# Convolution taps built per tile on VectorE, a partition-major GLU tile, four-tile y stores, and K/V outputs on ScalarE's queue

## The chip, the cores and the metric

One Trainium2 chip; the program runs on all 8 of its cores at once, each with its own tokens. Engines of a core: TensorE (PE), VectorE (DVE), ScalarE (ACT), GpSimd (POOL) and SyncE (SP); 16 DMA engines serve the queues of SP, ACT and POOL. The metric is the device time of the slowest core in microseconds (us). The kernel before takes 3317.89 us, the median of 3 runs (3315.07 to 3318.33).

## The reference

One layer of a hybrid decoder, width 2048, for 2 x 8192 prompt tokens and 128 x 4 sample tokens. Cut to what matters here:

```
n = rmsnorm(x); q, k, v, u, gl = split(n @ w_in)
ua, ub = split(u); u = ua * sigmoid(ub)            # GLU, 1024 channels
c  = depthwise_conv(u, 31 taps, causal) + b        # then layernorm, silu, @ w_conv_o
ya = sliding-window attention(q, k, v) with a sink, window 128, @ w_attn_o
h  = x + (sigmoid(g0) * ya + sigmoid(g1) * yc) @ w_out
y  = rmsnorm(h + relu(rmsnorm(h) @ w_up)^2 @ w_down)
```

Returned are y, the last 128 keys and values and the last 30 rows of u of each prompt, and the caches of the sample tokens moved on by 4.

## The kernel before, in words

Each core has 2048 prompt tokens (and 128 of halo before them) and 64 sample tokens, in three groups of 704, 704 and 640 + 64 columns (`GROUPS`). Channels lie on partitions, tokens on the free axis. Weights come as 128x4096 slabs, read as float32 and written as bfloat16, by GpSimd's DMA queue (`load_slab`) into a ring of five (`wsl`), so that four are on their way or waiting while one is used. `slab(after=...)` makes the next load wait for something else as well.

A group goes through `front` (keys, values, queries, attention, GLU, convolution), `gates` and `mlp`; the order of the work is the order in which the Python code records it, and every engine runs its own instructions in that order. `Prog.op` and `Prog.dma` add the waits: an operation waits for whoever last wrote or read what it touches. SBUF is tracked in pieces of 128 bytes, but **a DRAM tensor is one piece**: a copy into it waits until the one before it has landed, unless it is recorded with `merge=True`. All instructions are recorded in one helper, which is why the profile gives line 163 for everything. Small steps that fill gaps (attention units, the final scaling of the group before) are kept in the list `side` and taken one at a time by `step()` between groups of 16 matmuls.

The parts that the change touches:

- **GLU and convolution** (`glu`, `conv`, called in turn for channel tiles m = 0..7, `conv(m - 2)` after `glu(m)`). `glu(m)` makes u (`um`, 128 channels x L columns, L = 32 + the group's prompt columns). TensorE does the convolution as 8 x 4 matmuls per bank with 128 contraction rows: 4 shifts of 32 channels. For that u is written to DRAM (`ud`, ACT's queue) and copied back four times (`ush`, SP's queue), once per shift i, each into 32 partitions. `conv(6)` and `conv(7)` run out of `side` in `gates`, after the first and the fourth 16-matmul chunk.
- **Taps** (`cw`): a 128 x 1024 table per tile, a diagonal 32x32 block for each tap and quarter. `constants()` builds all eight on VectorE in group 0 (`cwst`), stores them to DRAM (`cwb`), and `glu` copies one back per tile.
- **y of the group before** (`final_tasks`): sixteen steps, each scales one 128 x 704 tile of H on VectorE and stores it (SP's queue). They are recorded at the start of the next group's `front`. gt, cw, ush (and in the last group um) lie over H.
- **ko, vo**: in the last group the last keys and values are staged in `kst` and `vst` and stored on SP's queue. Both lie over `rden[0]` and `rden[1]`, the denominators of the attention on VectorE. `vH` keeps the values that the next group needs.

Of the kernel before, what the change touches and what calls it, by code (L numbers as in the profile page):

```python
# [176 lines left out]
def build():  # L177
    nc = bass.Bass("TRN2", target_bir_lowering=False)
    es = ExitStack()
    with es:  # L180
# [27 lines left out]
        vso = dout("vso", [16, 124, 256])  # L208
        cso = dout("cso", [16, 26, 1024])

        cwb = nc.dram_tensor("cwb", [128, 8, 1024], BF16, kind="Internal").ap()

        ud = [nc.dram_tensor(f"ud{m}", [128, 32 + MT], BF16, kind="Internal").ap() for m in range(8)]

        P = Prog(nc, es)
        base = 16512
# [9 lines left out]
        def over(t, off, name, shape, dt):  # L226
            return P.sb(name, shape, dt, P.base[t.name] + off)
# [35 lines left out]
        gtH, cw, um, ush = [], [], [], []  # L263
        for i, last in enumerate((0, 1)):
            ng, nu = (QN, 672) if last else (384, 736)
            nq = 4 * (nu - 3) * 2
            nq = -(-nq // G) * G
            gtH.append([over(H, j * ng * 4, f"gt{i}{j}", [128, ng], F32) for j in range(2)])
            o = 2 * ng * 4
            cw.append([over(H, o + j * 2048, f"cw{i}{j}", [128, 4, 8, 32], BF16) for j in range(3)])  # L270
            o += 3 * 2048
            us = -(-nu * 2 // G) * G
            um.append([over(H if last else EX, j * us + (o if last else 0), f"um{i}{j}", [128, nu], BF16)
                       for j in range(2)])
            o += 2 * us if last else 0
            ush.append([over(H, o + j * nq, f"ush{i}{j}", [128, 4, nu - 3], BF16) for j in range(3)])
            assert o + 2 * nq <= 8 * HB
        tAH = over(H, 8 * HB, "tAH", [128, 4, MT], F32)
        tBH = over(H, 12 * HB, "tBH", [128, 4, MT], F32)
# [3 lines left out]
        tI = [over(X[2], i * 4096, f"tI{i}", [128, 4, 256], F32) for i in range(4)]  # L283
        xs = [over(t, o, f"xs{i}", [128, 16, n], F32)
              for i, (t, o, (_, n)) in enumerate(zip((H, H, H, X[1]), (0, 16384, 32768, 0), XCH))]
        cwst = over(X[2], 0, "cwst", [128, 8, 32, 32], BF16)
        ctap = over(X[2], 16384, "ctap", [128, 288], F32)
        wx = [over(X[0], i * 8192, f"wx{i}", [128, 4096], BF16) for i in range(3)]
        sqt = over(X[1], 0, "sqt", [128, 16, 128], F32)
        ylt = over(X[1], 8192, "ylt", [128, 16, 128], F32)  # L290
# [72 lines left out]
        def load_slab(after=()):  # L363
            k = loaded[0]
            if k >= len(order):
                return
            loaded[0] += 1
            s = slot(k)
            r = order[k] * 128
            P.dma("pool", wsl[s][:, :], wst[r:r + 128, :], f"d_w{s}", after=after)  # L370

        def slab(nk=16, load=True, after=()):
            k = nxt[0]
            nxt[0] += 1
            if k > 0 and load:
                load_slab(after)
            t = wsl[slot(k)]
            return t[:, :].rearrange("p (k c) -> p k c", k=nk)
# [37 lines left out]
        for q in range(4):  # L416
            P.dma("sp", xs[0][:, 4 * q:4 * q + 4, :], xp[0][:, 4 * q:4 * q + 4, :], f"d_x{q}")
        P.dma("sp", vec[:, :], vecs[:, :], "d_vec")
        P.dma("sp", ctap[:, :], cwd[:, :], "d_ct")
        P.op("dve", "memset", ap=onesf[:, :], constant=1.0 / D)  # L420
        P.op("dve", "memset", ap=onesb[:, :], constant=1.0)
        act(sq[:, 0:1], onesf[:, 0:1], AF.Sqrt)
# [41 lines left out]
        load_slab(after=[xs[2][:, 0, :]])  # L464
        first_load(3, [xs[2][:, 12, :]])
        load_slab()
        first_norm(0)

        def constants():
            P.op("dve", "tensor_scalar", out=hbg[:, :], in0=vec[:, V_BG:V_BG + 32], scalar1=0.5, scalar2=None,  # L470
                 op0=ALU.mult)
            P.op("dve", "tensor_scalar", out=vec[:, V_TP:V_TP + 248], in0=vec[:, V_TP:V_TP + 248], scalar1=0.5,
                 scalar2=None, op0=ALU.mult)
            act(esk[:, :], vec[:, V_SK:V_SK + 16], AF.Exp)
            for a in range(2):
                for hh in range(2):
                    hs = slice(hh * 64, hh * 64 + 64)
                    kv = 2 * a + hh
                    P.op("dve", "tensor_copy", out=esk2[hs, a, :], in_=esk[hs, kv * 4:kv * 4 + 4])
            for m in range(8):  # L480
                P.op("dve", "tensor_tensor", out=cwst[:, m, :, :],
                     in0=ctap[:, 32 * m:32 * m + 32].unsqueeze(2).broadcast_to([128, 32, 32]),
                     in1=ctap[:, 256:288].unsqueeze(1).broadcast_to([128, 32, 32]), op=ALU.mult)
            P.dma("sp", cwb[:, :, :], cwst[:, :, :, :].rearrange("p m t c -> p m (t c)"), "d_cwb")

        def loader(g, ring):
            R = len(ring)
# [41 lines left out]
        def final_tasks(g):  # L529
            M = gw[g][1]  # L530

            def fin():
                for c0, n in chunks_of(M):
                    rstd(LR, S2, c0, n)

            def out(k):
                stt(H[:, k, 0:M], H[:, k, 0:M], v1(V_GF + k), LR[:, 0:M], ALU.mult, ALU.mult)
                P.dma("sp", yo[g][:, k, :], H[:, k, 0:M], f"d_y{k}")

            return [fin] + [lambda k=k: out(k) for k in range(16)]  # L540

# [131 lines left out]
        def front(g):  # L673
# [21 lines left out]
            if not first:  # L695
                P.op("act", "copy", out=kT[:, :, 0:128], in_=kH[:, :, :])
                P.op("act", "copy", out=vtok[:, 0, :], in_=vH[:, :])
                side.extend(final_tasks(g - 1))
            ko0 = 128 - halo

# [20 lines left out]
            if first:  # L721
                wk = slab()
                keys(wk, *XCH[0])
                first_norm(1)
                keys(wk, *XCH[1])
                wv = slab(load=False)
                for t in range(4):
                    vals(wv, t)
                first_norm(2)
                load_slab()  # L730
                keys(wk, *XCH[2])
                vals(wv, 4)
                first_norm(3)
                keys(wk, *XCH[3])
                vals(wv, 5)
                vals(wv, 6)
                load_slab()
                constants()
            else:
                w = slab()  # L740
                for c0, n in chunks_of(W):
                    keys(w, c0, n)
                if last:
                    P.dma("sp", ko[:, :, :], kst[:, :, :], "d_ko")
                    sample_load()
                w = slab()
                for t in range(-(-W // 128)):
                    vals(w, t)
                if last:
                    P.dma("sp", vo[:, 0, :], vst[:, 0, :], "d_vo")  # L750
                    P.dma("sp", vo[0:64, 1, :], vst[0:64, 1, :], "d_vo1")
            if not last:
                assert Mp % 128 == 64
                P.dma("sp", vH[0:64, :], vtok[64:128, nb, :], "d_vh0")
                P.dma("sp", vH[64:128, :], vtok[0:64, nb + 1, :], "d_vh1", merge=True)

            pi = [0]

# [127 lines left out]
            def glu(m):  # L886
                u = um_[m % 2]
                wl = slab(after=[ud[m - 1]] if m else ())
                P.dma("sp", cw_[m % 3][:, :, :, :], cwb[:, m, :].rearrange("p (b t c) -> p b t c", b=4, t=8),
                      f"d_cw{m % 3}")  # L890
                if not first:
                    P.op("act", "copy", out=u[:, 0:32], in_=cuT[:, m, :])
                if last:
# [23 lines left out]
                if not last:  # L917
                    P.op("act", "copy", out=cuT[:, m, :], in_=u[:, Mp:Mp + 32])
                z = ush_[m % 3]
                P.dma("act", ud[m][:, 0:L], u[:, 0:L], f"d_ud{m % 2}")  # L920
                for i in range(4):
                    P.dma("sp", z[32 * i:32 * i + 32, :, 0:L - 3],
                          ud[m].rearrange("(q p) c -> p q c", q=4)[:, :, i:i + L - 3], f"d_ul{m % 3}{i}",
                          merge=(i > 0))

            def conv(m):

                z = ush_[m % 3]
                c_w = cw_[m % 3]
                A = S1 if m == 0 else cf[m % 2]  # L930
                for c0, n in PC:
                    b = bank()
                    for t in range(8):
                        for q in range(4):
                            P.op("pe", "matmul", inc=(t == 7), out=b[32 * q:32 * q + 32, 0:n], lhsT=c_w[:, q, t, :],
                                 rhs=z[:, q, 1 + 4 * t + c0:1 + 4 * t + c0 + n], start=(t == 0), stop=(t == 7))
                    act(A[:, c0:c0 + n], b[:, 0:n], AF.Identity, scale=0.5, bias=v1(V_CB + m))
                add_square(S2, A[:, 0:Mp], m == 0, 0, Mp, sq[:, 0:Mp])
                if m > 0:
                    tt(S1[:, 0:Mp], S1[:, 0:Mp], A[:, 0:Mp], ALU.add)  # L940
                P.op("dve", "tensor_copy", out=cT[:, m, 0:Mp], in_=A[:, 0:Mp])
# [52 lines left out]
        def gates(g):  # L994
# [10 lines left out]
                    P.dma("sp", H[:, m, 0:M], xin[g][:, m, halo:W], f"d_h{m % 4}")  # L1005

            def gate(p, t, bias):
                w = slab()
                for j in range(2):
                    jj = 2 * p + j  # L1010
                    for c0, n in CH:
                        b = fm(w, j, nT, halo + c0, n)
                        act(t[:, jj % 4 if p < 2 else j, c0:c0 + n], b[:, 0:n], AF.Tanh, scale=0.5,
                            bias=hbg[:, bias + jj:bias + jj + 1])
                        step()
# [429 lines left out]
```

How the kernel before makes its waits and increments, by code:

```python
            def run(eng, name):  # L157
                for waits, ins, inc in self.streams[name]:
                    for s, v in waits:
                        eng.wait_ge(self.semh[s], v)
                    if ins is None:
                        continue
                    i = getattr(eng, ins[0])(**ins[1])
                    if inc is not None:
                        i.then_inc(self.semh[inc[0]], inc[1])
```

## Time and profile before

| | us |
|---|---|
| median of 3 runs | 3317.89 |
| the profiled execution | 3325.52 |
| its span on the slowest core (core 6) | 3323.9 |
| spans of the eight cores | 3282.9 to 3323.9 |
| PE busy | 3175.3 (96%) |
| VectorE busy | 2020.0 (61%) |
| ScalarE busy | 1147.0 (35%) |
| GpSimd busy | 833.0 (25%) |
| HBM read | 775.75 MB |

A busy PE is not a PE at its peak, since matmuls are pipelined: a 128x352 matmul is listed with 315 ns, while 64 of them follow each other in 9.72 us. Three stretches of the span are the groups: the fronts of groups 1 and 2 begin near 1140 and 2230 us. The clock that TensorE was granted has two levels, 1.0 and 0.5 of full speed; the rows give its mean.

### The profile page before, as it was taken

The page shows a single profiled execution, that of the slowest core. Times are in us where ns is not written, and L with a number is a line of the kernel's source. Part 1 is how long each engine was busy: PE and PEld are TensorE (multiplying, and loading weights), DVE is VectorE, ACT ScalarE, POOL GpSimd, SP SyncE. Part 2 cuts the span into 40 slices and gives each one's busy share as a digit, 9 for nine tenths or more (in the row PEclk, how much of TensorE's full clock was granted, in tenths as well). Part 3 has the DMA queues.
Part 4 walks back from the last instruction along what each step waited for, and adds up shares of the span by engine and source line. Part 5 has one row for each costly group of instructions (what it writes and reads, how often), then busy time and mean ns, then how long its engine had stood idle before and what let it go on. Part 6 is the DMA issues. An engine that isn't in the chain of part 4 may idle for free.

```text
span 3323.9 us, 62478 instructions; the slowest of 8 cores (3282.9 to 3323.9 us)
## 1 busy us (share of the span) xinstructions
PE 3175.3 (96%) x22468; PEld 2059.4 (62%) x22468; DVE 2020.0 (61%) x3029; ACT 1147.0 (35%) x2458; POOL 833.0 (25%) x879
## 2 busy tenths in 40 slices
PE   6998999999999988999999999998999999999998
PEld 4655666666666655566666666665556666666667
DVE  4454335978776644433497877662872259787765
ACT  2333224534434232322353433422331135344342
POOL 0220000253453021000025354401310002535440
PEclk7999999999999999999999999999999999999999
DMA  7786986677778976688966676798767665766783
GB/s 150 136 163 111 161 169 115 115 124 119 127 122 144 183 154 141 123 160 169 168 121 120 121 126 120 136 192 173 164 120 156 110 131 102 126 118 126 123 143 98
DMA packets 98526, 455.15 MB, mean 137 GB/s; under 512 B 10768, under 2 KB 31184, under 8 KB 55376
## 3 DMA queue, kind: packets, MB, share of 16 engines
q0 software_dynamic: 48240, 349.36, 61.7%
q1 hardware_dynamic: 46240, 96.87, 10.5%
q10 hardware_dynamic: 3744, 4.92, 0.4%
q8 instruction: 186, 3.05, 0.4%
q14 instruction: 116, 0.95, 0.1%
HBM read 775.75 MB, written 30.33 MB: 243 GB/s over the span
## 4 chain that ended last, share of the span: by engine, by line
PE 70%; DVE 14%; DMA 10%; issue 4%; ACT 1%; DVEq 0%; SPq 0%; POOL 0%; ACTq 0%; POOLq 0%
PE ps L163 70%; DMA y<-H 5%; DVE a2p L163 2%; DMA xrX<-x 2%; DVE wE L163 2%; DVE wD L163 2%; DMA wsl<-wst 1%; DVE wS L163 1%; DMA ush<-ud 1%; DVE a2e L163 1%; DVE ct L163 1%; DVE ctEX L163 1%; DVE ctS L163 1%; DVE rden L163 1%; DMA ud<-um 1%
## 5 line engine op out<-in xcount | busy, mean ns | idle before, releaser
L163 PE MATMUL ps<-nT,wsl 128*128 128x352 bf16 (+3 forms) x5632 | 875.7, 315 | 25.3 <-DVE qoT L163 9.7
L163 PEld LDWEIGHTS ps<-nT,wsl 128*128 128x128 bf16 x5632 | 550.2, 99 | 345.2 <-issue 60.1
L163 POOL DMA_DIRECT2D wsl<-wst x326 | 182.4, 560 | 1450.8 <-PE ps L163 1249.5
L163 ACT ACTIVATE ps<-ps 128x352 f32<-128x352 f32 x504 | 225.7, 448 | 545.3 <-PE ps L163 345.7
L163 PE MATMUL ps<-a2p,wsl 128*128 128x352 bf16 (+2 forms) x2464 | 375.8, 305 | 12.7 <-DVE a2p L163 8.5
L163 PEld LDWEIGHTS ps<-a2p,wsl 128*128 128x128 bf16 x2464 | 235.8, 98 | 129.4 <-issue 16.9
L163 DVE TENSOR_TENSOR wS<-wsl 128x2048 bf16<-128x2048 bf16 x168 | 263.7, 1569 | 13.5 <-DMA wsl<-wst 13.5
L163 PE MATMUL ps<-hbe,wD 128*128 128x352 bf16 x1536 | 260.5, 312 | 5.4 <-DVE wD L163 5.4
L163 PE MATMUL ps<-hbp,wsl 128*128 128x352 bf16 x1536 | 260.6, 313 | 2.3 <-DVE hbp L163 1.3
L163 PE MATMUL ps<-hbp,wS 128*128 128x352 bf16 x1536 | 260.5, 312 | 0.0
L163 PE MATMUL ps<-mixT,wsl 128*128 128x352 bf16 x1536 | 232.6, 315 | 6.0 <-DMA wsl<-wst 5.2
L163 DVE TENSOR_TENSOR wD<-wsl 128x2048 bf16<-128x2048 bf16 x168 | 206.5, 1229 | 0.0
L163 PEld LDWEIGHTS ps<-mixT,wsl 128*128 128x128 bf16 x1536 | 151.0, 98 | 87.1 <-issue 7.0
L163 PEld LDWEIGHTS ps<-hbe,wD 128*128 128x128 bf16 x1536 | 149.6, 98 | 86.4 <-issue 8.4
L163 PEld LDWEIGHTS ps<-hbp,wsl 128*128 128x128 bf16 x1536 | 150.0, 98 | 82.6 <-issue 4.0
L163 PEld LDWEIGHTS ps<-hbp,wS 128*128 128x128 bf16 x1536 | 150.2, 98 | 79.0 <-issue 0.6
L163 DVE SCALAR_TENSOR_TENSOR tAH<-tAH,ps 128x352 f32<-128x352 f32 x96 | 50.0, 521 | 227.5 <-PE ps L163 226.4
L163 POOL TENSOR_TENSOR ct<-ct,LM 128x352 f32<-128x352 f32 x84 | 108.0, 1286 | 307.6 <-DVE ct L163 307.6
L163 PE MATMUL ps<-a2e,wD 128*128 128x352 bf16 x1056 | 181.1, 313 | 0.0
L163 PE MATMUL ps<-a2p,wS 128*128 128x352 bf16 x1056 | 181.0, 313 | 0.0
L163 DVE TENSOR_TENSOR wE<-wsl 128x1024 bf16<-128x1024 bf16 x168 | 174.5, 1038 | 0.0
L163 DVE TENSOR_TENSOR H<-ps,H 128x352 f32<-128x352 f32 (+2 forms) x184 | 87.8, 489 | 132.3 <-ACT c L163 78.2
(189 smaller groups left out, 4393.6 us busy)
## 6 DMA issues: line engine op xcount, KB each, us to landing
wsl<-wst POOLq DMA_DIRECT2D x326, 1024.0 KB, 8.9
H<-x SPq DMA_DIRECT2D x48, 352.0 KB, 8.7
ush<-ud SPq DMA_DIRECT2D x64, 183.2 KB, 10.0
xrP<-x SPq DMA_DIRECT2D x32, 352.0 KB, 5.8
xrX<-x SPq DMA_DIRECT2D x32, 352.0 KB, 23.0
y<-H SPq DMA_DIRECT2D x32, 352.0 KB, 3.0
cw<-cwb SPq DMA_DIRECT2D x24, 256.0 KB, 10.6
ush<-ud SPq DMA_DIRECT2D x32, 167.2 KB, 9.0
```

What stands on the lines that cost most here:

```text
L163: i = getattr(eng, ins[0])(**ins[1])
```

## The change

Four edits. (1) `final_tasks` stores y four H tiles at a time. (2) The taps are no longer staged through DRAM: a 128 x 288 table `ctb` in bfloat16 is loaded once per group on GpSimd's queue, into a part of LM, and VectorE builds `cw` for one tile at the start of each `glu(m)`. (3) `ud[m]` is laid out as 32 rows that hold the four 32-channel quarters of u one after the other; it is written by four copies of 32 partitions each, and copied back by four copies whose rows are 4L - i elements long instead of four pieces of L - 3. The first gate slab's load also waits for ud of tile 7. (4) ko, vo and vH are issued from ScalarE's queue.

```diff
-        ud = [nc.dram_tensor(f"ud{m}", [128, 32 + MT], BF16, kind="Internal").ap() for m in range(8)]
+        ud = [nc.dram_tensor(f"ud{m}", [32, 4 * (32 + MT)], BF16, kind="Internal").ap() for m in range(8)]
...
+        ctb = over(LM, 2176, "ctb", [128, 288], BF16)
...
+        P.dma("pool", ctb[:, :], cwd[:, :], "d_ct")
         first_norm(0)
...
-            for m in range(8):
-                P.op("dve", "tensor_tensor", out=cwst[:, m, :, :],
-                     in0=ctap[:, 32 * m:32 * m + 32].unsqueeze(2).broadcast_to([128, 32, 32]),
-                     in1=ctap[:, 256:288].unsqueeze(1).broadcast_to([128, 32, 32]), op=ALU.mult)
-            P.dma("sp", cwb[:, :, :], cwst[:, :, :, :].rearrange("p m t c -> p m (t c)"), "d_cwb")
...
-                P.dma("sp", yo[g][:, k, :], H[:, k, 0:M], f"d_y{k}")
+                if k % 4 == 3:
+                    P.dma("sp", yo[g][:, k - 3:k + 1, :], H[:, k - 3:k + 1, :], f"d_y{k // 4}")
...
-                    P.dma("sp", ko[:, :, :], kst[:, :, :], "d_ko")
+                    P.dma("act", ko[:, :, :], kst[:, :, :], "d_ko")
...
-                    P.dma("sp", vo[:, 0, :], vst[:, 0, :], "d_vo")
-                    P.dma("sp", vo[0:64, 1, :], vst[0:64, 1, :], "d_vo1")
+                    P.dma("act", vo[:, 0, :], vst[:, 0, :], "d_vo")
+                    P.dma("act", vo[0:64, 1, :], vst[0:64, 1, :], "d_vo1")
...
-                P.dma("sp", cw_[m % 3][:, :, :, :], cwb[:, m, :].rearrange("p (b t c) -> p b t c", b=4, t=8),
-                      f"d_cw{m % 3}")
+                P.op("dve", "tensor_tensor", out=cw_[m % 3][:, :, :, :].rearrange("p b t c -> p (b t) c"),
+                     in0=ctb[:, 32 * m:32 * m + 32].unsqueeze(2).broadcast_to([128, 32, 32]),
+                     in1=ctb[:, 256:288].unsqueeze(1).broadcast_to([128, 32, 32]), op=ALU.mult)
...
-                P.dma("act", ud[m][:, 0:L], u[:, 0:L], f"d_ud{m % 2}")
+                for q in range(4):
+                    P.dma("act", ud[m][:, q * L:q * L + L], u[32 * q:32 * q + 32, 0:L], f"d_ud{m % 2}{q}",
+                          merge=(q > 0))
                 for i in range(4):
-                    P.dma("sp", z[32 * i:32 * i + 32, :, 0:L - 3],
-                          ud[m].rearrange("(q p) c -> p q c", q=4)[:, :, i:i + L - 3], f"d_ul{m % 3}{i}",
+                    P.dma("sp", z[32 * i:32 * i + 32, 0:4 * L - i], ud[m][:, i:4 * L], f"d_ul{m % 3}{i}",
                           merge=(i > 0))
...
-                w = slab()
+                w = slab(after=() if p or bias else [ud[7]])
```

SyncE's queue at the start of group 2, before (y is stored from H, ush is the tile for the convolution, copied back from ud):

```order
L163 DMA y<-H 128x704 x3
L163 DMA ko<-kst 128x384
L163 DMA y<-H 128x704 x6
L163 DMA vo<-vst 128x256
L163 DMA vo<-vst 64x256
L163 DMA y<-H 128x704 x7
L163 DMA cw_99<-cwb 128x1024
L163 DMA ush_104<-ud 32x4x669 x4
```

and the same place now:

```order
L163 DMA y<-H 128x2816 x4
L163 DMA ush_104<-ud 32x2688
L163 DMA ush_104<-ud 32x2687
L163 DMA ush_104<-ud 32x2686
L163 DMA ush_104<-ud 32x2685
```

Sixteen y stores with ko and vo between them have become four, and the copies of ush follow at once; the copy of cw is gone.

ScalarE's queue at the same place now, where ko and vo stand behind the writes of their own source tiles (kst, vst) and ahead of the copies of the queries:

```order
L163 ACTIVATE kst<-ps 128x192
L163 DMA ko<-kst 128x384
L163 ACTIVATE vtok<-ps 128x256 x5
L163 ACTIVATE vst<-ps 128x256
L163 ACTIVATE vtok<-ps 64x256
L163 ACTIVATE vst<-ps 64x256
L163 DMA vo<-vst 128x256
L163 DMA vo<-vst 64x256
L163 ACTIVATE qoT<-ps 128x352 x10
```

Three DMA issues have been put between ScalarE's copies out of PSUM; nothing else has moved there.

VectorE in group 2 at the start of `glu(4)` now (S and cT belong to the convolution of tile 1, cw is the new build, um the GLU product, rden an attention denominator):

```order
L163 TENSOR_TENSOR S_57<-S_57,sq 128x640
L163 TENSOR_TENSOR S_56<-S_56,cf_72 128x640
L163 CAST cT<-cf_72 128x640
L163 TENSOR_TENSOR cw_100<-ctb 128x1024
L163 SCALAR_TENSOR_TENSOR um_102<-gt_97,ps 128x352
L163 TENSOR_TENSOR rden_69<-ps,esk_79 128x512
```

The build stands between the convolution's last operation and the first GLU product of the tile; before, the product followed the cast directly.

## Rows read from the trace of the kernel before

**Rows 1.** Span and mean granted TensorE clock of two of the cores.
```profile
core 2: 3296.8 us, clock 0.987
...
core 6: 3323.9 us, clock 0.981
```

**Rows 2.** TensorE waits of core 6: in all, times, longest, us.
```profile
PE ps L163 <- DMA ush<-ud: 44.1, 5, 22.8
...
PE ps L163 <- DVE qoT L163: 11.4, 2, 9.7
```

**Rows 3.** TensorE timeline: start, us, instruction, count, [idle before, releaser].
```profile
188.56 2.58 PE L163 MATMUL ps<-ush,cw 128*32 128x352 bf16 x64
...
269.48 4.89 PE L163 MATMUL ps<-ush,cw 128*32 128x352 bf16 x64 [10.65 <-DMA ush<-ud]
...
1258.13 4.18 PE L163 MATMUL ps<-ush,cw 128*32 128x352 bf16 x64 [22.77 <-DMA ush<-ud]
...
1341.12 4.88 PE L163 MATMUL ps<-ush,cw 128*32 128x352 bf16 x64 [8.06 <-DMA ush<-ud]
...
2294.19 7.33 PE L163 MATMUL ps<-nT,wsl 128*128 128x352 bf16 x48
...
2314.67 9.72 PE L163 MATMUL ps<-nT,wsl 128*128 128x352 bf16 x48 [9.66 <-DVE qoT L163]
```

**Rows 4.** Stage by stage: length, engines' busy time, granted clock, DMA share, GB/s.
```profile
1200.00:1260.00 60.00, 37.23 (x272) 21.96 (x273) 22.73 (x20) 11.69 (x29) 10.94 (x21) 0.81 0.79 164
```

**Rows 5.** SyncE's queue at the start of group 1.
```profile
1144.70 55.06 SPq L163 DMA_DIRECT2D y<-H  x9
...
1202.40 36.70 SPq L163 DMA_DIRECT2D y<-H  x7
...
1239.67 2.58 SPq L163 DMA_DIRECT2D ush<-ud  x4
```

**Rows 6.** SyncE's queue at the start of group 2.
```profile
2262.63 0.50 SPq L163 DMA_DIRECT2D ko<-kst  x1
...
2307.19 2.92 SPq L163 DMA_DIRECT2D vo<-vst  x2
```

**Rows 7.** VectorE at the start of group 2.
```profile
2282.20 1.43 DVE L163 TENSOR_SCALAR rden<-ps,esk 64x64 f32<-64x64 f32 x4 [33.38 <-DMA ko<-kst]
...
2309.58 0.69 DVE L163 TENSOR_TENSOR rden<-ps,esk 128x512 f32<-128x512 f32 x1 [19.54 <-DMA vo<-vst]
```

**Rows 8.** Chain of waits: start, us, what.
```profile
243.99 13.76 DMA ud<-um
...
1316.95 5.28 DMA ud<-um
...
1323.80 16.98 DMA ush<-ud
...
2307.19 2.30 DMA vo<-vst
```

**Rows 9.** DMA queues from 1313.5 to 1316.5: packets, MB, share of 16 engines.
```profile
q0 software_dynamic: 69, 0.57, 92.0%
...
q1 hardware_dynamic: 57, 0.08, 9.3%
```

**Rows 10.** Costliest groups: busy us, mean ns, idle before.
```profile
L163 DVE TENSOR_TENSOR cwst<-ctap 128x1024 bf16<-128x1024 f32 x8 | 9.2, 1219 | 0.0
...
L163 DVE TENSOR_TENSOR wS<-wsl 128x2048 bf16<-128x2048 bf16 x168 | 263.7, 1569 | 13.5 <-DMA wsl<-wst 13.5
```

**Rows 11.** Two GLU tiles of group 2.
```profile
2366.00:2380.00 14.00, 14.00 (x146) 8.33 (x144) 12.95 (x17) 5.51 (x14) 5.41 (x8) 1.00 0.71 157
...
2399.00:2418.00 19.00, 15.67 (x154) 9.00 (x152) 18.38 (x20) 7.59 (x17) 8.81 (x11) 1.00 0.52 116
```

**Rows 12.** TensorE waits of core 2.
```profile
PE ps L163 <- DMA ush<-ud: 17.1, 5, 6.4
...
PE ps L163 <- DVE qoT L163: 12.2, 2, 10.4
```

More of the change, by code:

```diff
@@ L209, in build @@
         cso = dout("cso", [16, 26, 1024])
-        cwb = nc.dram_tensor("cwb", [128, 8, 1024], BF16, kind="Internal").ap()
-        ud = [nc.dram_tensor(f"ud{m}", [128, 32 + MT], BF16, kind="Internal").ap() for m in range(8)]
+        ud = [nc.dram_tensor(f"ud{m}", [32, 4 * (32 + MT)], BF16, kind="Internal").ap() for m in range(8)]
         P = Prog(nc, es)
@@ L265, in build @@
             ng, nu = (QN, 672) if last else (384, 736)
-            nq = 4 * (nu - 3) * 2
+            nq = 4 * nu * 2
             nq = -(-nq // G) * G
@@ L275, in build @@
             o += 2 * us if last else 0
-            ush.append([over(H, o + j * nq, f"ush{i}{j}", [128, 4, nu - 3], BF16) for j in range(3)])
+            ush.append([over(H, o + j * nq, f"ush{i}{j}", [128, 4 * nu], BF16) for j in range(3)])
             assert o + 2 * nq <= 8 * HB
@@ L285, in build @@
               for i, (t, o, (_, n)) in enumerate(zip((H, H, H, X[1]), (0, 16384, 32768, 0), XCH))]
-        cwst = over(X[2], 0, "cwst", [128, 8, 32, 32], BF16)
-        ctap = over(X[2], 16384, "ctap", [128, 288], F32)
+        ctb = over(LM, 2176, "ctb", [128, 288], BF16)
         wx = [over(X[0], i * 8192, f"wx{i}", [128, 4096], BF16) for i in range(3)]
@@ L418, in build @@
         P.dma("sp", vec[:, :], vecs[:, :], "d_vec")
-        P.dma("sp", ctap[:, :], cwd[:, :], "d_ct")
         P.op("dve", "memset", ap=onesf[:, :], constant=1.0 / D)
@@ L697, in front @@
                 P.op("act", "copy", out=vtok[:, 0, :], in_=vH[:, :])
+                P.dma("pool", ctb[:, :], cwd[:, :], "d_ct")
                 side.extend(final_tasks(g - 1))
@@ L749, in front @@
                 if last:
-                    P.dma("sp", vo[:, 0, :], vst[:, 0, :], "d_vo")
-                    P.dma("sp", vo[0:64, 1, :], vst[0:64, 1, :], "d_vo1")
+                    P.dma("act", vo[:, 0, :], vst[:, 0, :], "d_vo")
+                    P.dma("act", vo[0:64, 1, :], vst[0:64, 1, :], "d_vo1")
             if not last:
                 assert Mp % 128 == 64
-                P.dma("sp", vH[0:64, :], vtok[64:128, nb, :], "d_vh0")
-                P.dma("sp", vH[64:128, :], vtok[0:64, nb + 1, :], "d_vh1", merge=True)
+                P.dma("act", vH[0:64, :], vtok[64:128, nb, :], "d_vh0")
+                P.dma("act", vH[64:128, :], vtok[0:64, nb + 1, :], "d_vh1", merge=True)
             pi = [0]
@@ L935, in conv @@
                             P.op("pe", "matmul", inc=(t == 7), out=b[32 * q:32 * q + 32, 0:n], lhsT=c_w[:, q, t, :],
-                                 rhs=z[:, q, 1 + 4 * t + c0:1 + 4 * t + c0 + n], start=(t == 0), stop=(t == 7))
+                                 rhs=z[:, q * L + 1 + 4 * t + c0:q * L + 1 + 4 * t + c0 + n], start=(t == 0), stop=(t == 7))
                     act(A[:, c0:c0 + n], b[:, 0:n], AF.Identity, scale=0.5, bias=v1(V_CB + m))
```

## The prediction

> **What bounds the kernel now.** I read the spans of the cores first: they differ by 41 us (3282.9 to 3323.9 us in the page's first line), and the time is that of core 6 [rows 1]. TensorE is busy 96% of its span, so all that a change away from TensorE can give is idle time of TensorE and the slow clock after it. The second view is who TensorE waits for: the longest entry is the copies of the GLU tile back from DRAM, 44.1 us in five waits, and 11.4 us go to VectorE's qoT [rows 2]. The third view, TensorE's own timeline, says where: three of the five waits make 10.65 + 22.77 + 8.06 = 41.5 us, in front of the convolution of tile 7 in group 0, of tile 0 in group 1 and of tile 6 in group 1; the fourth large gap, 9.66 us, is in group 2 [rows 3]. Behind each gap the same 64 matmuls, 2.58 us at full clock, take 4.2 to 4.9 us [rows 3]. In the stretch of the longest gap the granted clock is 0.81 on the mean [rows 4], a part of it thus at the lower of the two levels, 1.2 GHz: a gap costs itself and about 2 us more.
>
> Why the copies are late is not the same in the three places. In group 1 SyncE hands out sixteen y stores one after the other, from 1144.70 to 1239.1, and only then the first copies of ush [rows 5]; TensorE had wanted them at 1258.13 - 22.77 = 1235.4. Each y store waits for the one before it to land, since all write one DRAM tensor. In group 2 the same line of stores holds back ko to 2262.63 and vo to 2307.19 [rows 6]; their source tiles lie where VectorE writes its denominators, so VectorE waits 33.38 and 19.54 us [rows 7] and TensorE 9.66 us. At the ends of groups 0 and 1 no y is involved: there the write of ud (13.76 us in group 0, 5.28 in group 1) and the copy back (16.98 us in group 1) are slow in themselves [rows 8]. While a weight slab is in flight, each DMA engine takes about one packet of the slab and one of the copy in turn: in 3 us 69 packets of q0 and 57 of q1. q0's took 92.0% of 48 engine-us, so 0.64 us each, q1's 9.3%, so 0.08 us each [rows 9]. A copy of 1466-byte rows thus waits eight times as long as it moves.
>
> The Trainium skill ("DMA: Bandwidth & Descriptors", Queues, rings and completion order) says that an engine goes round its queues by packets, but that a packet typically holds 9 to 17 descriptors, all drained before the engine turns to another queue. By that rule long rows would gain no larger share here; the counts above, 69 to 57, speak for turns of one row. By the row's turns the sum below stands; by the page's, the second rival.
>
> **The change part by part.** *y.* Sixteen serial stores become four of 11264-byte rows. A copy row of 1466 bytes takes 0.08 us, so one of 11264 about 0.6, and a turn with a slab's packet 1.24 us; 128 rows on 16 engines are 8 turns, 9.9 us, and with some 2.3 us to land (as vo did on a quiet queue, [rows 8]) each store takes 12 us, the four about 50. SyncE is free at about 1197 instead of 1239, more than 30 us before TensorE wants the first tile: the 22.77 us go, and with them 4.18 - 2.58 = 1.6 us of slow convolution [rows 3]. An engine free of slab traffic only makes it earlier. What is late next is the GLU tile itself, by the same path as everywhere else.
>
> *GLU tile.* ud holds 32 rows with the four 32-channel blocks side by side. The write is four copies instead of one with the same rows, so three more issues on ScalarE and three more landing signals per engine: some 1 to 3 us later. The copy back has 32 rows of 5888 bytes instead of 128 of 1466: on 16 engines 4 copies x 2 rows = 8 turns of 0.64 + 4 x 0.08 = 0.96 us, 7.7 us, where 32 turns of 0.72 us made 23 us at worst and 16.98 was seen. The first gate slab now waits for ud of tile 7, so the write that took 13.76 us beside a slab should take about the 5.28 of group 1. Group 0: issued at 243.99, written by 251, copied by 261 at the very worst and 255 with a free start, wanted at 269.48 - 10.65 = 258.8. Group 1, tile 6: issued at 1316.95, written by 1324, copied by 1329 to 1334, wanted at 1333.1. I take both waits as gone, 10.65 + 8.06 us, with (4.89 - 2.58) + (4.88 - 2.58) = 4.6 us of slow clock; the bounds are 0 (all stays) and 23.3. The delayed slab is loaded four slabs ahead of its use, and a slab is 64 matmuls, 4 x 2.44 us, so some 39 us; if that cover were gone, it would cost the delay, about 5 us a group.
>
> *Conv taps.* Gone are eight builds (9.2 us of VectorE) in group 0, the store and 24 copies of them. The small table ctb is loaded once per group by GpSimd between weight slabs, into a part of LM that lies idle there: nothing, the same 39 us of slabs ahead cover it. New are 24 builds of the same 128x1024 shape from bfloat16. The nearest row is the old build, 1.219 us; half of a 128x2048 bfloat16 tensor_tensor is 0.78 [rows 10]. I take 1.22, the same shape. In groups 0 and 1 VectorE works little over half the time (22.73 of 60 us in [rows 4], with TensorE idle for 23 of them) and the build stands behind operations that already wait for the same convolution: nothing. In group 2 it is not hidden. The GLU tile from 2366 to 2380 has 12.95 us of VectorE in 14, TensorE full; the one from 2399 to 2418 has 18.38 in 19 and TensorE only 15.67 [rows 11]. Before 2366 the gaps take up a build; here the first tile pays about 0.2, two tiles like the second and the tail behind them 1.2 each: 3.8 us. Bounds: 0, and 8 x 1.22 = 9.8.
>
> *ko, vo, vH on ScalarE's queue.* ko is issued when its tile is written, at about 2238 instead of 2262.63, vo at 2249 instead of 2307.19. VectorE's two waits end before TensorE needs it, and the gap of 9.66 us goes with 9.72 - 7.33 = 2.4 us of slow matmuls [rows 3]. vH and ko wait for ScalarE's own writes alone. One wait is added: the second vo copy waits for the first, as both write one tensor, and it waits in ScalarE's queue. Behind it stand the qoT copies that empty PSUM. TensorE fills eight banks at 7.33 / 3 = 2.44 us per 16 matmuls [rows 3], 19.5 us of cover; the first vo copy takes between 2.3 us [rows 8] and the 19.6 from ko's issue at 2262.63 to VectorE's start at 2282.20 [rows 6, 7]. By the nearest, vo itself, plus turns beside a slab and a y store, I expect some 12: nothing, 0 to 5 at the upper end.
>
> *Sum*, against the profiled execution's own 3325.52 us (span 3323.9): group 0 10.65 + 2.31 = 13.0; group 1 22.77 + 1.60 + 8.06 + 2.30 = 34.7; group 2 9.66 + 2.39 - 3.8 = 8.2; together 55.9, so 3269.6. The median of the timed runs, 3317.89, lies 7.6 us under the profiled one. As the waits vary between cores, part of this is longer waits in that one execution, which go anyway; I subtract half, 3.8, and forecast 3266. Core 2 is a check that another core doesn't set the end much later: 3296.8 [rows 1] less its 17.1 and 10.4 [rows 12], less some 6 us of slow clock, plus 3.8, gives 3267.
>
> **The rivals.** *The last tiles still wait.* ud's four copies land later than I think, or the rows are no faster, and groups 0 and 1 keep the waits at their ends. For it: both sums above end within 2 us of the wanted time at the worst. Against: the 24 tap copies and half of the packets are gone. It gives back 13.0 + 10.4 = 23.4: 3289.
>
> *Turns of many rows.* If an engine drained many rows per turn, the copy back would gain nothing from long rows, but y's four landings would still replace sixteen; the end-of-group waits stay but for the tap copies removed: 3285. [Rows 9] are against it.
>
> *VectorE sets group 2.* The builds cost all 9.8 us, and the small gaps of TensorE bring the lower clock for a part of it, some 4 us: 3266 + 6 + 4 = 3276. For it: 18.38 of 19 us.
>
> *The short copies use few engines, and the kernel is slower.* A copy of 32 rows may not spread over 16 engines. On 4 engines the 128 rows of the four copies are 32 turns of 0.96 us, 31 us per tile, where the queue has one tile per 14 us in group 2 [rows 11]: each of 24 tiles is then some 15 us late, 24 x 15 - 56 = 300 us slower, about 3620. It decides from 8 engines down, where 128 / 8 x 0.96 = 15.4 us pass 14. Against: the old copies already had 32 partitions on the SBUF side, with 128 rows. The skill (same page, Why a DMA increments its semaphore by 16 and not by 1) has a copy use the largest number up to 16 that divides the slowest dimension of both sides; 32 gives 16. No run here shows it.
>
> **How the numbers follow.** Forecast 65%, 3256 to 3277; the last tiles 15%; turns of many rows 4%; VectorE 7%; few engines 5%; 4% that something unseen takes the gain back, within 7 us of before. The 80% range runs from 3254 (the builds free and the whole 7.6 us gone) to 3290. This kernel's measurement tells 0.2%, 6.6 us, from no change: faster 0.91, same 0.03, slower 0.06.
>
> **What would show it.** In the profile after: four y rows on SyncE, done near 1200, and no TensorE wait for ush over 2 us; ush landing in under 10 us; VectorE starting the sample denominators without a DMA as releaser; 24 builds near 1.2 us; VectorE without gaps in the last three GLU tiles of group 2, and TensorE's gaps there larger by some 4 us. I am wrong if ush waits stay in front of tiles 6 and 7, if TensorE waits for cw or for a weight slab in front of a GLU tile, or if ScalarE's stop behind vo reaches TensorE.

## The result, and the profile after

The kernel after the change takes 3295.35 us (the median of five runs), the one before 3318.33 in the same runs; their ratio is 0.9922, 95% interval 0.9905 to 0.994. The change gains 23 us where 52 were forecast, and 3295.35 lies outside the range of 3254 to 3290. Executions in which one die runs at a lower granted clock, two of the five after and one of the five before, count in these two medians and in no comparison below; without them the medians are 3294.6 and 3318.1.

The spans of three cores after the change (the slowest is core 4 now):

```profile
core 2: 3280.5 us, clock 0.990
...
core 4: 3287.2 us, clock 0.990
...
core 6: 3272.4 us, clock 0.990
```

Core 6, from which the sum was read [rows 1], lost 51.5 us of its span, nearly the 55.9 of the sum. Core 2 lost 16.3, and core 4 became 4.3 us longer (it had 3282.9 us). So the sum came true on the core where it was made, and not in the time.

What TensorE of core 6 waits for (in all, times, longest), against [rows 2]:

```profile
PE ps L163 <- DVE um L163: 7.4, 4, 2.7
...
PE ps L163 <- DMA ush<-ud: 5.9, 4, 2.7
```

The 44.1 us of waits for ush are 5.9. What has grown is the wait for um, the GLU product, 7.4 us where it was 1.0: VectorE is late. Tile 7 of group 0, which waited 10.65 us in [rows 3], waits 1.09, and its 64 matmuls take 2.58 us again:

```profile
255.49 2.58 PE L163 MATMUL ps<-ush,cw 128*32 128x352 bf16 x64 [1.09 <-DMA ush<-ud]
```

SyncE's queue in group 1, against [rows 5]:

```profile
1131.02 33.33 SPq L163 DMA_DIRECT2D y<-H  x4
1199.59 14.32 SPq L163 DMA_DIRECT2D ush<-ud  x8
```

The four stores are handed out in 33 us, and 35 us later the first ush copies go out unhindered. VectorE's first sample denominator in group 2, against [rows 7], now waits for TensorE's sums and for no DMA:

```profile
2228.80 1.43 DVE L163 TENSOR_SCALAR rden<-ps,esk 64x64 f32<-64x64 f32 x4 [29.38 <-PE ps L163]
```

The other side is VectorE in the GLU stage of group 2 (core 6, tile 3 to 4), with what GpSimd does meanwhile:

```profile
2303.82 0.82 DVE L163 TENSOR_TENSOR S<-S,sq 128x640 f32<-128x640 f32 x1 [1.15 <-ACT um L163]
2304.56 1.23 DVE L163 TENSOR_TENSOR S<-S,cf 128x640 f32<-128x640 f32 x1
2305.71 0.62 DVE L163 CAST cT<-cf 128x640 bf16<-128x640 f32 x1
2306.26 1.65 DVE L163 TENSOR_TENSOR cw<-ctb 128x1024 bf16<-128x1024 bf16 x1
...
2304.33 1.66 POOL L163 TENSOR_SCALAR win<-stb 128x512 bf16<-128x512 bf16 x1
2305.96 3.62 POOL L163 TENSOR_SCALAR_AFFINE_SELECT PT<-PT 128x512 bf16<-128x512 bf16 x4
```

The build takes 1.65 us here, not 1.22; VectorE first waits 1.15 us for ScalarE, and its second sum takes 1.23 us where the first takes 0.82.

To see where the time went in all cores and not in one, I cut each core's span at fixed matmuls and took, for each stretch, the mean over the eight cores of the profiled execution, minus that of the kernel before (us). "Ends" are the stretches from the convolution of tile 0 to the first matmul on mixT, groups 0 and 1 together. "y" is the front of group 1 up to the convolution of tile 0, "front 2" the same in group 2. "Tiles 0-6" and "7 on" are group 2 from the convolution of tile 0 to that of tile 6, and on to mixT. "Mean span" is over the eight cores of all timed runs compared (standard error 0.3 to 1.3); before it is 3302.6 to 3304.5. Of e8 only cores 4 to 7 can be compared, so its cells are empty.

| kernel | ratio, 95% | mean span | ends | y | front 2 | tiles 0-6 | 7 on |
|---|---|---|---|---|---|---|---|
| after | 0.9922 (0.9905 to 0.994) | 3283.9 | -14.1 | -12.1 | -10.8 | +9.7 | +0.6 |
| e1 no taps | 0.9925 (0.9898 to 0.9953) | 3281.2 | -9.6 | -12.2 | -10.9 | +3.4 | +1.1 |
| e2 taps only | 0.9994 (0.9982 to 1.0006) | 3300.7 | -8.1 | -5.3 | +0.4 | +5.7 | -1.0 |
| e3 GLU tile only | 1.0004 (0.9992 to 1.0016) | 3302.6 | -8.9 | +0.6 | +0.6 | +4.0 | +0.7 |
| e4 y and K/V | 0.9927 (0.9909 to 0.9944) | 3281.2 | -1.9 | -12.2 | -11.4 | -0.1 | 0.0 |
| e5 ud on SyncE | 0.9918 (0.9899 to 0.9938) | 3278.2 | -11.3 | -12.2 | -10.5 | +5.7 | +0.3 |
| e6 and no taps | 0.9914 (0.9897 to 0.993) | 3276.8 | -10.6 | -12.1 | -11.1 | +0.3 | +0.8 |
| e7 y only | 0.993 (0.9905 to 0.9955) | 3279.4 | -4.9 | -12.1 | -10.9 | -0.5 | -0.2 |
| e8 K/V only | 1.0107 (1.0048 to 1.0166) | | | | | | |
| e9 K/V on SyncE | 0.9902 (0.9884 to 0.9919) | 3277.8 | -9.3 | -12.1 | -11.3 | -0.3 | +1.3 |
| e10 slab after ush | 0.9871 (0.9854 to 0.9888) | 3269.4 | -17.7 | -12.1 | -10.9 | -0.5 | +0.3 |
| e11 slab, no wait | 0.9892 (0.9876 to 0.9908) | 3276.1 | -5.7 | -12.2 | -11.1 | -0.1 | -0.2 |
| e12 builds on GpSimd | 0.9891 (0.9874 to 0.9908) | 3273.9 | -13.9 | -12.1 | -10.6 | +4.2 | +0.9 |
| e13 after, slab moved | 0.9888 (0.9867 to 0.9909) | 3275.0 | -18.3 | -12.1 | -10.6 | +8.8 | -0.6 |

A stretch that an edit doesn't touch moves by up to 5 us in a single profile ("ends" in e7, "y" in e2), so that a smaller difference in one cell of those two columns says nothing; the columns of group 2 repeat within about 1 us.

### The profile page after: what moved, and what is told of

Read it like the earlier page. It is cut to its first block, busy times and chain, and to the rows that moved or that the text cites. A ratio compares the mean times of both kernels' runs of the same rounds, so it can differ in the third digit from the quotient of the medians.

```text
span 3287.2 us, 62707 instructions; the slowest of 8 cores (3272.4 to 3287.2 us)
## 1 busy us (share of the span) xinstructions
PE 3169.0 (96%) x22468; PEld 2057.5 (63%) x22468; DVE 2041.3 (62%) x3045; ACT 1145.4 (35%) x2458; POOL 842.7 (26%) x882
## 4 chain that ended last, share of the span: by engine, by line
PE 77%; DVE 12%; DMA 6%; issue 3%; ACT 1%; DVEq 0%; SPq 0%; ACTq 0%; POOLq 0%
PE ps L163 77%; DMA xrX<-x 2%; DVE a2p L163 2%; DVE wD L163 2%; DVE wE L163 2%; DMA wsl<-wst 1%; DMA xs<-xp 1%; DVE wS L163 1%; DVE a2e L163 1%; DVE ct L163 1%; DVE ctEX L163 1%; DVE ctS L163 1%; DVE rden L163 1%; DMA ush<-ud 1%; DMA ud<-um 0%
## 5 line engine op out<-in xcount | busy, mean ns | idle before, releaser
L163 PE MATMUL ps<-nT,wsl 128*128 128x352 bf16 (+3 forms) x5632 | 872.9, 314 | 22.8 <-DVE nT L163 12.0
L163 PE MATMUL ps<-a2p,wsl 128*128 128x352 bf16 (+2 forms) x2464 | 375.8, 305 | 12.7 <-DVE a2p L163 8.6
```

Of the source, the lines that this page charges most:

```text
L163: i = getattr(eng, ins[0])(**ins[1])
```

## The experiments

**Which edit does what (e1 to e4, e7, e8).** Each kernel leaves out one edit or has one or two alone.

```diff
 # e1: the changed kernel, but
-                P.op("dve", "tensor_tensor", out=cw_[m % 3][:, :, :, :].rearrange("p b t c -> p (b t) c"),
...
+                P.dma("sp", cw_[m % 3][:, :, :, :], cwb[:, m, :].rearrange("p (b t c) -> p b t c", b=4, t=8),
...
```

> The changed kernel with edit 2 undone: the taps are staged through DRAM and copied back per tile as before; y, the GLU tile and the K/V outputs stay changed. Theory (the eight builds in group 2, where VectorE is full, cost the 10 to 13 us by which the stretch from the convolution of tile 0 to that of tile 7 grew): that stretch is back at its length of before within 2 us on every core, and the time is about 3284 us where the changed kernel takes 3295. Rival A (the four writes of ud and their issues on ScalarE cost it): the stretch stays 8 to 13 us longer and the time is 3295, or more, since the tap copies come back to SyncE's queue. Rival B (another core, with other waits, sets the end whatever is done in group 2): the stretch shrinks but the time stays above 3290.

e2 is the kernel before with edit 2 alone, e3 with edit 3 alone, e4 with edits 1 and 4.

> The kernel before with edit 2 alone: taps built on VectorE per tile. Theory: the stretch of group 2 from the convolution of tile 0 to tile 7 is 8 to 13 us longer, nothing else gets more than 2 us shorter, and the time is 3324 to 3330 us beside 3318 of the kernel before. Rival A (the ud writes cost it): 3316 to 3320. Forecast's own sum (3.8 us): 3320 to 3322.

> The kernel before with edit 3 alone: GLU tile partition-major, written by four copies, copied back in long rows. Theory: the waits in front of tiles 6 and 7 of groups 0 and 1 go (2 to 19 us by core), group 2's stretch from tile 0 to tile 7 is as before within 2 us, 22 us in front of tile 0 of group 1 stay: 3303 to 3310 us. Rival A: the same gain, but group 2's stretch 8 to 13 us longer: 3313 to 3320.

> The kernel before with edits 1 and 4: y stores of four tiles, ko, vo and vH on ScalarE's queue. Theory: the wait in front of tile 0 of group 1 goes (2 to 23 us by core) and VectorE's denominators no longer wait for DMA in group 2 (9 to 12 us on every core): 3294 to 3300 us, since the cores that are slowest lose some 20 to 25. Both rivals say the same; if it stays above 3310, the stalls removed here were not on the path of the slowest core.

In e1, 6.3 of the 9.7 us in "tiles 0-6" go, but 3.4 stay, and the mean span falls by 3 us, the time to 3287.77, not 3284: the theory that the builds cost it all fell, and rival A has the rest. e2 shows the builds' price by itself, 5.7 us; yet at 3314.36 us it is not slower than before, against its theory, so about as much was gained elsewhere. That the tap copies, now gone, gave it back at the ends is likely, but not shown: its -8.1 there is not far above the 5 us by which that column moves anyway. e3 shows +4.0 without any build. It gains at the ends, loses in group 2, and takes 3319.09 us, a ratio of 1: the theory of a gain of 8 to 15 us was wrong, and its rival A had the time, though the stretch to tile 7 is 6.3 us longer and not 8 to 13. e4, at 3292.1 us, alone has the whole gain of the changed kernel.

What e3 pays with stands in core 2's timeline of the GLU stage in group 2 (start, us, instruction, idle before). Before:

```profile
2333.69 0.33 ACTq L163 DMA_DIRECT2D ud<-um  x1
...
2336.21 0.82 DVE L163 TENSOR_TENSOR S<-S,sq 128x640 f32<-128x640 f32 x1
```

and in e3:

```profile
2338.47 2.93 ACTq L163 DMA_DIRECT2D ud<-um  x4
2341.50 0.94 ACT L163 ACTIVATE cf<-ps,vec 128x320 f32<-128x320 f32 x2 [8.44 <-DVE wac L163]
...
2343.38 0.82 DVE L163 TENSOR_TENSOR S<-S,sq 128x640 f32<-128x640 f32 x1 [2.59 <-ACT um L163]
```

Four issues hold ScalarE for 2.93 us where one took 0.33. The copy of the convolution out of PSUM (cf) and its square stand behind them, and VectorE, which had no idle time there, waits 2.59 us for the square.

e7 is edit 1 alone, e8 edit 4 alone:

```diff
 # e7: the kernel before, but
-                P.dma("sp", yo[g][:, k, :], H[:, k, 0:M], f"d_y{k}")
+                if k % 4 == 3:
+                    P.dma("sp", yo[g][:, k - 3:k + 1, :], H[:, k - 3:k + 1, :], f"d_y{k // 4}")
 # e8: the kernel before, but ko, vo, vH
-                    P.dma("sp", ko[:, :, :], kst[:, :, :], "d_ko")
+                    P.dma("act", ko[:, :, :], kst[:, :, :], "d_ko")
```

> The kernel before with edit 1 alone (y stored four tiles at a time). Theory (a core's wait in front of tile 0 of group 1 varies between 2 and 23 us, mean 12): that step is 12 us shorter on the mean of the cores, VectorE's wait for ko and vo in group 2 gets shorter too, since fewer stores stand ahead of them, but not nothing; 3303 to 3308 us. The forecast's sum for one core: 24.4 us shorter, 3294.

> The kernel before with edit 4 alone (ko, vo and vH on ScalarE's queue; y stays sixteen stores). Theory: the gap of 9 to 11 us in group 2 goes on every core, 3305 to 3309 us; the two edits add up. Rival (the gap comes back at the first copies of ush, which now wait behind the sixteen stores): 3313 to 3318.

Both expectations failed, e7's on the good side (3289.53 us): the y edit alone closes the gap of group 2 as well. On core 6, ko goes out at 2196.44, and VectorE waits for TensorE alone:

```profile
2196.44 0.34 SPq L163 DMA_DIRECT2D ko<-kst  x1
2196.89 14.20 SPq L163 DMA_DIRECT2D y<-H  x2
2211.18 23.53 SPq L163 DMA_DIRECT2D vo<-vst  x2
...
2236.71 1.43 DVE L163 TENSOR_SCALAR rden<-ps,esk 64x64 f32<-64x64 f32 x4 [29.61 <-PE ps L163]
```

e8 is slower than before, 3335 to 3365 us in three runs, slower than both its theory and its rival have it; on cores 4 to 7 of its profile the front of group 2 is 8 to 15 us longer. The gap at VectorE goes and comes back larger in front of the convolution of tile 0, since its copies still stand behind sixteen y stores (core 6, at a clock of 0.98):

```profile
2225.16 103.71 SPq L163 DMA_DIRECT2D y<-H  x16
...
2342.02 3.97 PE L163 MATMUL ps<-ush,cw 128*32 128x320 bf16 x64 [18.59 <-DMA ush<-ud]
```

In the kernel before, VectorE's stop had hidden that wait: there the first copies of ush go out at 2326.49, and TensorE reaches tile 0 at 2344.91 without waiting. Both gaps have one cause, the sixteen serial stores.

**Who issues ud, and where the builds run (e5, e6, e9, e12).**

```diff
 # e5: the changed kernel, e6 also with the taps through DRAM, but
-                    P.dma("act", ud[m][:, q * L:q * L + L], u[32 * q:32 * q + 32, 0:L], f"d_ud{m % 2}{q}",
+                    P.dma("sp", ud[m][:, q * L:q * L + L], u[32 * q:32 * q + 32, 0:L], f"d_ud{m % 2}{q}",
 # e12: e5, but
-                P.op("dve", "tensor_tensor", out=cw_[m % 3][:, :, :, :].rearrange("p b t c -> p (b t) c"),
+                P.op("pool" if last else "dve", "tensor_tensor", out=cw_[m % 3][:, :, :, :].rearrange("p b t c -> p (b t) c"),
```

> The changed kernel with the four writes of ud issued from SyncE instead of ScalarE. Theory (the issues of the four writes hold ScalarE 1.7 to 3 us per tile, VectorE waits behind it for sq, and VectorE sets the pace of group 2): the stretch from the convolution of tile 0 to that of tile 7 in group 2, 12 us longer than before on the mean of the cores in the changed kernel, is 5 to 7 us longer here (the builds' part), VectorE's waits for ScalarE in front of the S adds go, and the time is 3286 to 3290 us where the changed kernel has 3295. Rival (the four writes and the copies back are slow as transfers, whoever issues them): the stretch stays 11 to 13 us longer and the time 3293 to 3297.

> The changed kernel with the taps staged through DRAM as before and the four writes of ud issued from SyncE. Theory: group 2's stretch from tile 0 to tile 7 is within 2 us of before, the shorter waits at the ends of groups 0 and 1 stay, and it is the fastest so far: 3279 to 3284 us (3290 without the second step). Rival (the transfers themselves): the stretch stays 5 to 7 us longer, 3288 to 3292.

> As e6 (taps through DRAM, ud written from SyncE's queue, y in four stores, GLU tile partition-major), with ko, vo and vH back on SyncE's queue. Theory (once y is four stores, ko and vo wait only behind one or two of them, so edit 4 has nothing left to give): the time and the mean span are those of e6 within 2 us, 3282 to 3287 us, and TensorE has no wait over 3 us before the first convolution of group 2. Rival (edit 4 is worth its 9 to 12 us by itself): VectorE's denominators wait for ko and vo again and the time is 3292 to 3297.

> As e5 (the changed kernel with ud written from SyncE's queue), with the eight builds of group 2 on GpSimd. Theory (the builds cost because VectorE has no free time there): the stretch from tile 0 to tile 7 in group 2, 5.7 us longer than e6's in e5, is within 2 us of e6's, and the mean span 3 to 6 us under e5's. Rival (VectorE is slowed by GpSimd's reads beside it, as its S additions were: 1.55 us instead of 0.82): a build of some 3 us on GpSimd takes 3 to 5 us from VectorE in each tile and the stretch gets no shorter, or longer by up to 20 us.

"Tiles 0-6" goes from +9.7 to +5.7 (e5) and +0.3 (e6): 4.0 us were ScalarE's issues, 5.4 the builds. The stretch of the expectations reaches to tile 7 and is 8.0 and 2.7 us longer than before, a little over what was expected: the last step, 2.3 to 2.4 us, stayed (below). The medians are 3287.64, as expected, and 3284.57, 0.6 above. e9 is within 1 us of e6 in the mean span: with y in four stores, moving ko, vo and vH gives nothing that these runs can tell (they ran on two chips). e12 met neither theory in this stretch: only 1.5 of the 5.4 us came back, though the mean span fell by 4.3, as its theory had it (on another chip), and a build took 1.91 us on GpSimd, not some 3. Core 2 shows why for one tile: a cast that takes 0.49 us takes 2.24 while the build runs on GpSimd.

```profile
2311.68 2.24 DVE L163 CAST cT<-cf 128x640 bf16<-128x640 f32 x1
...
2326.30 0.49 DVE L163 CAST cT<-cf 128x640 bf16<-128x640 f32 x1
...
2311.65 1.91 POOL L163 TENSOR_TENSOR cw<-ctb 128x1024 bf16<-128x1024 bf16 x1
```

The cast ends 0.36 us after the build's end at 2313.56, as if it had started only then. The Trainium skill ("SBUF — State Buffer", SBUF: two separate sides) says that GpSimd and VectorE, in some of its operations, share a pair of ports, which one holds for a whole instruction while the other fully blocks; these rows agree. Whether it is the whole of the missing 3.9 us is open.

**The gate slab's wait (e10, e11, e13).** In the changed kernel the first gate slab waits for ud of tile 7. On core 2 in group 2 it starts 0.34 us after the copies back of that tile:

```profile
2383.27 1.69 SPq L163 DMA_DIRECT2D ush<-ud  x4
...
2383.61 0.59 POOL L163 DMA_DIRECT2D wsl<-wst  x1 [12.54 <-DMA ud<-um]
...
2394.32 4.46 PE L163 MATMUL ps<-ush,cw 128*32 128x320 bf16 x64 [5.28 <-ACT cT L163]
```

The wait is put down to ScalarE's cT, but the copies landed last, the fourth 9.5 us after its issue (issues, KB, us to landing):

```profile
ush<-ud SPq DMA_DIRECT2D x1, 168.0 KB, 4.3
ush<-ud SPq DMA_DIRECT2D x1, 167.9 KB, 4.9
ush<-ud SPq DMA_DIRECT2D x1, 167.9 KB, 7.8
ush<-ud SPq DMA_DIRECT2D x1, 167.8 KB, 9.5
```

```diff
 # e10: e6, and e13: the changed kernel, but (e11: e6 with slab() alone)
-                w = slab(after=() if p or bias else [ud[7]])
+                w = slab(after=() if p or bias else [ush[last][7 % 3][:, 0:1]])
```

> As e6, but the first gate slab's load waits for the copy back of tile 7 instead of its ud. Theory (with the wait for ud the slab is issued in the same half microsecond as the copies back, and they take 10.7 us beside it where 4.2 was seen without): the step from the convolution of tile 6 to that of tile 7 in group 2, 14.0 us on the mean of the cores in e6, is 11.3 to 12 here, and the mean span 2 to 4 us shorter. Rival (the copies are late because um is): it stays at 13.5 to 14.5. If the four slabs ahead don't cover the later load, the step behind grows by what is gained.

> As e6, but the first gate slab's load waits for nothing of the GLU tile, as in the kernel before. Theory: in group 2 the slab is issued a few microseconds ahead of ud and shares the engines with ud instead of the copies; the step to tile 7 is 12 to 13 us, the ends of groups 0 and 1 get 0 to 3 us longer, the time is within 2 us of e6. Rival (the wait protects ud): ud of tile 7 takes over 10 us and the step to tile 7 is over 15 us in one of the groups.

> The changed kernel as it is, with one edit: the first gate slab's load waits for the copy back of tile 7 instead of its ud. Theory (what is left of the waits in front of tile 7 in the changed kernel is the slab that starts with the copies back): the three steps from the convolution of tile 6 to tile 7, 11.7, 11.9 and 14.0 us on the mean of the cores in the changed kernel, are 9.6 to 10.5 each, and the time is 3284 to 3289 us beside 3295; the steps of group 2 before it stay 9 to 10 us longer than before. Rival (with ud on ScalarE the copies are late in any case): the steps stay above 11 us and the time is 3292 to 3296.

e10 on the same core and tile:

```profile
ush<-ud SPq DMA_DIRECT2D x1, 168.0 KB, 2.6
ush<-ud SPq DMA_DIRECT2D x1, 167.9 KB, 3.1
ush<-ud SPq DMA_DIRECT2D x1, 167.9 KB, 3.3
ush<-ud SPq DMA_DIRECT2D x1, 167.8 KB, 3.6
```

```profile
2375.15 0.59 POOL L163 DMA_DIRECT2D wsl<-wst  x1 [16.39 <-DMA ush<-ud]
...
2376.08 2.37 PE L163 MATMUL ps<-ush,cw 128*32 128x320 bf16 x64
...
2382.01 7.82 PE L163 MATMUL ps<-nT,wsl 128*128 128x352 bf16 x32 [3.56 <-ACT tAH L163]
```

From the first issue to the last landing, on the mean of the cores, tile 7 of groups 0 and 1 needs for ud and ush: 12.4 + 7.3 us before, 5.5 + 10.5 after, 13.4 + 6.2 in e11, 6.4 + 5.8 in e10. The slab delays whichever of the two it meets: the wait for ud gives nothing that these runs can tell over no wait at all, with mean spans of 3276.8 in e6 and 3276.1 in e11 (on two chips). With it behind both, the steps from tile 6 to tile 7, 11.7, 11.9 and 14.0 us in the changed kernel, are 10.3, 10.0 and 9.6 in e10 and 10.1, 10.0 and 9.7 in e13: as expected for e13, which takes 3284.38 us, and more than expected for e10, whose mean span lies 7.4 us under e6's (on another chip). In group 2 the gain at tile 7 is spent a few matmuls later, in the last row above, on a wait for ScalarE. In e11 the steps are 14.1, 13.7 and 11.0: its rival was right as to ud (13.4 us), though the step stayed under 15. e10, at 3276.73 us, is the fastest: 0.9871 of before, and its interval ends below that of the changed kernel.

## Why the prediction was wrong, step by step

Two steps failed. The waits of one core in one execution were summed as if every core lost as much; and edit 3 was credited with 23.3 us while its issues on ScalarE and the slab's wait were put at nothing. The bullets take the terms one by one.

- **y.** The mechanism was right, the size was one core's. On core 6 the step was 22.8 us shorter (24.4 forecast), on the mean of the cores 12.1. That it was a draw shows in e2, which leaves the y stores as they were: there core 6's step is 21.2 us shorter by itself, and core 2's 12 us longer. The stores landed in 12.7 us on the mean in group 1 (12 forecast; 5.4 to 16.4) and in 12.7 to 17.2 in group 2, and were out of the way.
- **ko, vo, vH.** The gain of 12.05 us came (10.8 on the mean), but not from this edit: e7 has it without, and e8, which is this edit alone, is 1% slower. The forecast had seen that the same stores hold back ko and vo, and still credited this gap to the edit of ko and vo; the sum, which counts each gap once, wasn't hurt. The added wait for vo stopped ScalarE 14.8 us on core 6 and cost nothing, as worked out.
- **GLU tile.** This step failed. e3 puts its worth at nothing (1.0004) where 23.3 us were summed. On core 6 the two ends did get 12.5 and 10.8 us shorter in the changed kernel, as summed, but those too were one core's waits: in front of tiles 6 and 7 of groups 0 and 1 TensorE waited 14.8 us on the mean of the cores before, 7.3 in e3 and 5.0 after. The two ends are 8.9 us shorter in e3, and 4.7 are lost again in group 2. The copy back was to take 7.7 us at worst in place of 23; from first issue to last landing tiles 1 to 5 take 10.6 us on the mean after (12.6 before), 11.4 in e3, though the longest fell from 19.7 to 13.0. The Trainium skill's rule on packets ("DMA: Bandwidth & Descriptors", Queues, rings and completion order) would have long rows gain no larger share, and 1.2 of 12.6 us is nearer to that than to the forecast's turns of one row.
- **The slab's wait** was costed at nothing, with ud the only one to profit. Tile 7's ud did get faster in groups 0 and 1, 12.4 to 5.5 us, but the wait put the slab on top of the copies back, 7.3 to 10.5 us. Against a wait for the copies it cost 5.9 us by the mean spans of the two profiles, 8.9 by those of the timed runs (e13 against after, not measured together). This is the rival "the last tiles still wait" by another mechanism; it was given 15% and 3289.
- **ud's issues on ScalarE** were costed as "some 1 to 3 us later" for ud alone. What stands behind them on ScalarE, and VectorE behind that, wasn't followed: 4.0 us in group 2 (e5).
- **Builds.** 3.8 us forecast, 5.4 to 5.7 measured (e5 less e6, e2), inside the bounds of 0 to 9.8. A build takes 1.22 us, and up to 1.65 beside GpSimd. The rival "VectorE sets group 2" was right as to the place.
- **The sum.** Its terms for core 6 were 13.0, 24.4, 10.4, 12.05 and -3.8. On core 6 they came out as 12.5, 22.8, 10.8, 12.4 and -8.9; the mean over the cores gives 6.5, 12.1, 7.6, 10.8 and -10.3. The differences of the forecast from the mean, 6.5 + 12.3 + 2.8 + 1.3 + 6.5 = 29.4, are the size of the miss of 29.35 us; that they agree so closely is luck, as a stretch of a single profile is known to some us. Most of it is that core 6's waits were draws: over 22 runs of before, the mean spans are alike (3301 to 3308 us), and so are the eight cores, each taken over all these runs (3301 to 3308, core 6 the highest), while within a run the cores scatter by 9.3 us and the slowest lies 12.6 above the mean. A removed wait is worth its mean, plus what the scatter shrinks by: after, the slowest lies 7.6 us above, so the mean span gives 20 us and the scatter 5. The 3.8 us allowed for this was far too little, and core 2 as the check lost 16.3 us, not 29.7, since 10.6 us were added in its group 2 instead of 3.8 and 5.7 of its 17.1 us of waits for ush stayed.
- **Few engines:** false; the copies of 32 rows land in 2.5 to 12.5 us each.

## What to carry to other kernels

Where the time is that of the slowest core and the waits vary from core to core, size a removed wait by its mean over all cores, and look for one cause behind two gaps on one queue before giving each an edit of its own. When DMA issues are moved or multiplied, follow what stands behind them on the issuing engine to the engine that sets the pace. When a transfer is made to wait for another, look at which third one it will then meet.

## What the runs showed of the hardware

- Issuing DMAs costs the issuing engine time: one ud write took ScalarE 0.32 to 0.36 us in the kernel before, four in a row 1.72 to 4.79 after (median 2.26).
- A VectorE cast of 0.49 us took 2.24 us beside a GpSimd tensor operation of 1.91.
- Four copies issued together on one queue beside a weight slab took 4.3, 4.9, 7.8 and 9.5 us to land on core 2, in the order of issue; without the slab 2.6 to 3.6.
